# Two places for the normed input of a product, chosen by its distance from the weights modulo 256 bytes

**Profile.** One profiled execution on the slowest core, in us unless ns is written; L12 is line 12 of the kernel. 1 busy time (PEld: TensorE's weight loads), 2 busy tenths in 40 slices (PEclk: granted clock), 3 DMA queues, 4 the chain that ended last, 5 costly groups with the idle time before them and its releaser, 6 DMA issues.

```text
span 1523.3 us, 21865 instructions
## 1 busy us (share of the span) xinstructions
PE 1437.8 (94%) x8677; PEld 1234.8 (81%) x8680; DVE 1117.7 (73%) x1818; ACT 770.9 (51%) x1064; POOL 71.2 (5%) x82
## 2 busy tenths in 40 slices
PE   4899979999999999999999999999998899999998
PEld 4888756899878889777899888756786688799987
DVE  6798867799687757666886665999986765566653
ACT  3765656455444645444655434556556644344442
POOL 0000000000000000000000002730011000000000
PEclk8999999999999999999999999999999999999999
DMA  9866533698787543335666655333335343245551
GB/s 385 328 232 265 222 131 116 255 369 357 231 327 286 194 152 139 139 119 203 231 249 243 209 211 194 140 111 121 128 138 186 111 156 128 101 156 188 194 194 56
DMA packets 47252, 300.66 MB, mean 197 GB/s; under 512 B 8880, under 2 KB 9136, under 8 KB 12208
## 3 DMA queue, kind: packets, MB, share of 16 engines
q1 hardware_dynamic: 39984, 283.52, 50.1%
q0 software_dynamic: 1568, 8.39, 1.4%
q10 hardware_dynamic: 5600, 7.36, 1.4%
HBM read 295.03 MB, written 4.21 MB: 196 GB/s over the span
## 4 chain that ended last, share of the span: by engine, by line
PE 51%; DVE 21%; ACT 8%; issue 7%; PEld 6%; DMA 5%; PEldq 1%; SPq 0%; ACTq 0%; DVEq 0%
PE ps L1071 22%; PE ps L1063 18%; DVE ring_at_lo L1391 7%; PEld ps L1063 6%; ACT w_hi L1377 4%; DMA ring_at<-stream 4%; PE ps L1126 2%; DVE ring_at L1240 1%; PE ps L2696 1%; DVE arena_at L2267 1%; PE ps L1101 1%; DMA mask_bits<-masks 1%; DVE arena_at L3276 1%; DMA gain_rows<-arena_at 1%; DVE arena_at L3285 1%
## 5 line engine op out<-in xcount | busy, mean ns | idle before, releaser
L1391 DVE TENSOR_TENSOR ring_at_lo<-ring_at,w_hi 128x2048 fp32r<-128x2048 f32 x210 | 477.2, 2275 | 165.8 <-ACT w_hi L1377 165.1
L1377 ACT ACTIVATE w_hi<-ring_at 128x2048 fp32r<-128x2048 f32 x210 | 397.1, 1898 | 181.0 <-PE ps L1063 105.9
L1063 PE MATMUL ps<-w_hi,arena_at_lo 128*128 128x512 f32 x1104 | 301.3, 395 | 7.0 <-DVEq L4580 4.7
L1063 PEld LDWEIGHTS ps<-w_hi,arena_at_lo 128*128 128x128 f32 x1104 | 204.9, 188 | 50.0 <-DVEq L4580 5.1
L1071 PE MATMUL ps<-h_hi,w_hi 128*128 128x256 f32 x1344 | 221.6, 286 | 10.7 <-DVE ring_at_lo L1391 7.7
L1071 PE MATMUL ps<-h_hi,ring_at_lo 128*128 128x256 f32 x1344 | 212.8, 280 | 0.0
L1071 PE MATMUL ps<-hT_at_lo,w_hi 128*128 128x256 f32 x1344 | 212.6, 280 | 0.0
L1071 PEld LDWEIGHTS ps<-h_hi,w_hi 128*128 128x128 f32 x1344 | 184.6, 189 | 18.1 <-issue 11.1
L1071 PEld LDWEIGHTS ps<-h_hi,ring_at_lo 128*128 128x128 f32 x1344 | 182.2, 188 | 0.0
L1071 PEld LDWEIGHTS ps<-hT_at_lo,w_hi 128*128 128x128 f32 x1344 | 181.8, 188 | 0.0
L1063 PE MATMUL ps<-ring_at_lo,arena_at_lo 128*128 128x512 f32 x552 | 170.9, 391 | 0.0
(11 more groups left out here) (466 smaller groups left out, 1631.5 us busy)
## 6 DMA issues: line engine op xcount, KB each, us to landing
ring_at<-stream SPq DMA_DIRECT2D x266, 1024.0 KB, 4.9
arena_at_lo<-kept_hi POOLq DMA_DIRECT2D x4, 1024.0 KB, 7.8
arena_at<-bias ACTq DMA_DIRECT2D x4, 768.0 KB, 6.6
arena_at<-gain_rows ACTq DMA_DIRECT2D x4, 512.0 KB, 9.4
kept<-arena_at POOLq DMA_DIRECT2D x4, 512.0 KB, 4.7
arena_at<-kept ACTq DMA_DIRECT2D x2, 1024.0 KB, 6.1
x_res<-x SPq DMA_DIRECT2D x1, 1024.0 KB, 11.7
arena_at<-mem POOLq DMA_DIRECT2D x1, 1024.0 KB, 13.4
```

The costliest lines, as they stand in the source:

```text
L1063: mm = pe.matmul(k.ps[:, bank + t, :], x_tile(f, slice(t * P, (t + 1) * P)), w, start=first and n == 0, stop=last and n == 2)
L1377: act.activation(k.w_hi[:, r % HI, 0:n, :], k.ring[:, c % RING, 0:n, :], ACT.Identity).then_inc(k.hi_done, 1)
L1391: dve.tensor_tensor(k.w_lo[:, c % RING, 0:n, :], k.ring[:, c % RING, 0:n, :], k.w_hi[:, r % HI, 0:n, :].bitcast(F32), ALU.subtract).then_i ...
```

**Old kernel.**

| What | Value |
|---|---|
| Median of three runs | 1521.36 us (1520.67 to 1528.76) |
| The profiled execution's own time | 1525.1 us |
| Its span in the trace | 1523.3 us |
| TensorE matmuls busy | 1437.8 us, 94% |
| TensorE weight loads busy (overlap the matmuls) | 1234.8 us, 81% |
| VectorE busy | 1117.7 us, 73% |
| ScalarE busy | 770.9 us, 51% |
| Mean granted TensorE clock | 0.992 |

**Computes.**

```python
h = modulate(rmsnorm(x, norm_g[layer, 0]), sh1, sc1)      # layers 0 and 1
proj = h @ w_in                                           # in0: 5,696 columns used; in1: 6,176
...
u = jnp.square(jax.nn.relu(h @ mlp_w1[layer])) @ mlp_w2[layer]   # up0/up1: 4,096 columns; down0/down1
...
h = rmsnorm_2(x, norm_mix[l]); proj = h @ w_in[l]         # in2, in2_gate (layer 2)
x = x + merged @ w_out[l]                                 # mix_out
x = x + cross_attention(rmsnorm_2(x, norm_x[l]), ...)     # xq is the query product
x = x + swiglu(rmsnorm_2(x, norm_ffn[l]), ...)            # gate_up: 5,632 columns; swi_down
```

**Patch.** Two overlapping places in wider buffers.

The three buffers get 32 more floats in each partition, and a product's input is laid at offset 0 or at offset 32 floats (128 bytes). The gap of 16 floats ahead of `h_hi` goes, and `hT` starts at the same phase as the ring. Place 1 (128 bytes from the weights modulo 256) is the default; place 0 (0 bytes) is taken for in1 and for in2 with in2_gate.

```diff
+PHASE = 32
...
-        sb("high_gap", [P, 16])
-        self.h_hi = sb("h_hi", [P, KD, TOK], F32R)
+        high = sb("h_hi", [P, KD * TOK + PHASE], F32R)
...
-        sizes = (("ring", 64, [P, RING, CK, CN]), ("hT", 128, [P, KD, TOK]), ("arena", 64, [P, ARENA]))
+        sizes = (("ring", 64, [P, RING, CK, CN]), ("hT", 64, [P, KD * TOK + PHASE]), ("arena", 64, [P, ARENA]))
...
-        self.hT, self.h_lo = views["hT"], views["hT_lo"]
+        tiles = lambda t, at: t[:, at:at + KD * TOK].rearrange("p (f t) -> p f t", t=TOK)
+        self.inputs = [tuple(tiles(t, at) for t in (views["hT"], high, views["hT_lo"])) for at in (0, PHASE)]
+        self.place_input(1)
...
+    def place_input(self, n):
+
+        self.hT, self.h_hi, self.h_lo = self.inputs[n]
...
@@ class Join: its writes go to the views held when it was made
+        self.hi, self.lo = k.h_hi, k.h_lo
-            act.activation(k.h_hi[:, f, :], self.full[:, f, :], ACT.Identity,
+            act.activation(self.hi[:, f, :], self.full[:, f, :], ACT.Identity,
...
@@ around in1
+    k.place_input(0)
     join = Join(k, post, mods[1][:, 1, :], mods[1][:, 0, :], region(k, post.at_row).take(1, TOK)[:, 0, :],
...
+    k.place_input(1)
```

More of the change, by code:

```diff
@@ L427, in __init__ @@
         self.ring, self.w_lo = views["ring"], views["ring_lo"]
-        self.hT, self.h_lo = views["hT"], views["hT_lo"]
+        tiles = lambda t, at: t[:, at:at + KD * TOK].rearrange("p (f t) -> p f t", t=TOK)
+        self.inputs = [tuple(tiles(t, at) for t in (views["hT"], high, views["hT_lo"])) for at in (0, PHASE)]
+        self.place_input(1)
         self.arena, self.arena_lo = Arena(views["arena"]), views["arena_lo"]
         self.cond_row = self.arena.t[:, ARENA - D:ARENA]
-        self.hT_operand = Operand(self.hT[:, :, :], self.h_hi[:, :, :], self.h_lo[:, :, :])
         self.hi_done, self.lo_done = self.sem("weights_hi"), self.sem("weights_lo")
@@ L1672, in low @@
             dve.wait_ge(*m["turned_hi"].at(f + 1))
-            hi = k.h_hi[:, f, :].bitcast(F32)
+            hi = self.hi[:, f, :].bitcast(F32)
             if self.shift is None:
-                ins = dve.tensor_tensor(k.h_lo[:, f, :], self.full[:, f, :], hi, ALU.subtract)
+                ins = dve.tensor_tensor(self.lo[:, f, :], self.full[:, f, :], hi, ALU.subtract)
             else:
-                ins = dve.scalar_tensor_tensor(k.h_lo[:, f, :], self.full[:, f, :], self.shift[:, f:f + 1], hi,
+                ins = dve.scalar_tensor_tensor(self.lo[:, f, :], self.full[:, f, :], self.shift[:, f:f + 1], hi,
                                                ALU.add, ALU.subtract)
```

**After the run.** The kernel needs nearly the same time, 0.46% more.

The changed kernel is slower. Its median is 1534.89 us (14 runs, 1531.51 to 1537.35); the kernel before had 1527.99 us in the same comparison (14 runs, 1520.67 to 1537.09). The ratio is 1.0046, with a 95% interval of 1.0031 to 1.0061: some 7 us. The profiled execution took 1533.11 us at a mean granted clock of 0.987, with a span of 1531.3 us. (The kernel before had 1525.1 us, 0.992 and 1523.3 us in its own.)

What follows compares the result with a forecast made beforehand. TensorE's matmul pace was taken to bound the kernel where TensorE sets the pace. Gains of 4.4 us (token) and 6 us (feature), some 10 of 1521, gave 1511 us, in 8 of 10 cases between 1499 and 1523 us.

Steps and rivals of the forecast that it cites:

- The token gain: in1 and in2 with in2_gate at distance zero: token passes some 0.015 us cheaper, 2.9 and 1.5 us, 4.4 us together.
- granted clock of 1.00 in its stretches: Windows of down1 and up1, TensorE 100% busy: clock 1.00 in both, so the pace itself differs; no time counted for clock.
- The step that failed: up1, xq and gate_up at 128 bytes: 504 passes from 0.468 to 0.450 us, 9 us, counted as 6 us gain.
- The rival that it named: up1, xq, gate_up: 128 bytes worst, 504 passes 0.018 us dearer, 9 less 4.4 us, 1526 us; no chance of its own.
- The base: Whole kernel before the change: taken as 1521 us, from which some 10 us were subtracted.

**Why the prediction was wrong.**

The change puts the normed input of in0, up0, up1, xq and gate_up at 128 bytes from the weights, and that of in1, in2, in2_gate and mix_out at 0 bytes; before, all were at 64. The forecast was 1511 us, 10 us faster than 1521; the measured ratio is 1.0046, 7 us slower.

**Main cause: the feature products lose at 128 bytes.** These are the products in which the weights are stationary and the input moves, four matmuls to a pass. With the 128 bytes alone, and 64 for the rest, the kernel took 1534.75 us against 1530.20, a ratio of 1.0035 (1.0015 to 1.0054), at the same mean clock (0.9885 and 0.988). The span times the mean granted clock, a rough measure of the time at full clock, rose by 5.5 us. With the feature products put back to 64 bytes, and 0 kept for the others, the ratio fell from 1.0046 to 1.001. So the 128 bytes make some 0.0035 of the 0.0046. Two terms seen in the traces come near the 5.5 us; that they are the whole of it is argued. A pass is slower by 0.003 us than the usual pace at 64 bytes (0.474 instead of 0.471 us; 322 to 323 matmuls in a window of 38 us instead of 325), some 2 us over up0, up1 and gate_up. (in0 has 0.476 instead of 0.471 us, for its 192 passes up to 1 us more.) And at 64 bytes a product sometimes runs most of an execution at the faster pace of 0.453 us a pass (338 matmuls in such a window): in each of five traces with these products at 64 bytes, exactly one of up1 (twice), xq (twice) and gate_up (once) did, worth 192, 48 or 264 passes times 0.018 us, so 3.5, 0.9 or 4.8 us, 2.7 on average. In three traces at 128 bytes none did. That five traces stand for all runs is an estimate; in two of them dummy matmuls stood right ahead of up1, and these are the two in which up1 was fast.

**The token gain was right in direction and is given back by the clock.** In a token pass the input is stationary and the weights move, two matmuls to a pass. The prediction read distance 0 as 0.015 us cheaper for it. It is cheaper by nearly that: in mix_out a pass fell from 0.467 to 0.453 us. The prediction counted 2.9 us for in1 and 1.5 for in2 with in2_gate. From the start of its first weight load to that of its last in1 took 174.7 us at 0 bytes and 176.2 at 64 (trace with 128 bytes for the other products), 1.5 us less: its token stretches gave 2.1 us, and 0.8 went back in its 96 feature passes, not priced, which went from 0.471 to 0.480 us (median start to start). In both traces of the kernel before in1 took 177.7 us, but there the clock was at its lower level for a while behind a pause (granted 0.57 and 0.69 in a window of 4 us). in2 gave some 0.6 to 1 us, though its length varies by 1.5 us or more among traces at one distance, and mix_out, not counted, 0.5. With distance 0 alone the kernel gained 2.7 us by span times clock, and with the pauses filled 4.5, against the 4.4 of the prediction. Without the filling its mean clock fell from 0.988 to 0.9855, and its time stayed (ratio 1.001, 0.9986 to 1.0035).

**The clock wasn't in the sum.** The prediction took the granted clock of 1.00 in its stretches for that of the whole. The mean clock of the changed kernel's runs is 0.986 against 0.988 and 0.989 of the kernel before (19 and 29 runs of other comparisons), so the time lost to the lower level (span times one minus clock) is 21.4 instead of 16.4 to 18.3 us. Of the 7 us, that is 3 to 5; the paces, loss and gain together, are the other 2 to 3 (span times clock of 1511.8 against 1509.1 and 1509.4). In its trace the clock fell to 1.2 GHz after pauses of TensorE of 2.5 and 3.0 us (in front of up1, in in2) and in the cross attention. It does so in the kernel before too, in other places from one trace to the next. With dummy matmuls in five such pauses the changed kernel came out nearer to the kernel before (ratio 1.003 instead of 1.0046) where the kernel before lost (1.0021), and 0.6 us were left between them. The Trainium skill, in "TensorE: Matmul & The Clock Gate", Part 1, "What's actually happening", says that the clock gate has two states and is set by how busy TensorE has been; the rows agree, with 0.51 and 1.00 in neighbouring stretches. Why distance 0 goes with the lower mean clock isn't settled: in the trace with the 128 bytes alone, whose runs kept 0.9885, the pause in front of up1 was 2.9 us, longer than in the changed kernel's, and the clock stayed at its upper level behind it (four matmuls in 1.20 us instead of 2.07).

**The step that failed** is "if it brings feature products from 0.468 to 0.450 us, ... I count about two thirds of that gain": a distance without a row was given the pace that token products have at distance 0, cut by a third, as a gain of 6 us. The runs show a loss of 5.5 us in its place, with passes of 0.474 us and, in three traces, none of 0.453. The rival that it named, that 128 bytes is the worst distance, was nearer in direction, though it priced a pass at 0.018 us more and the traces show 0.003; at 0 bytes the feature passes are worse still (0.480 us). The clock, at nothing in the sum, is the second term that was missing. The trace of before held the warning: in xq, at the very same 64 bytes, a pass took 0.454 us, with 91 matmuls in a window of 10 us, while up1 and gate_up had 0.471 (a second trace of the same kernel had 0.471 in xq, with 87 in such a window). A pace that varies at one distance is no property of the distance alone.

In the first trace of before, xq (busy, count, clock, DMA share, GB/s):

```profile
1264.00:1274.00 10.00, 10.00 (x91) 1.00 0.54 210
```

The base, too, was low: 1521.36 us of three runs became 1527.99 of 14, so the upper end of the range, 1523 us, lay below the kernel before itself. The ratio, not the absolute time, carries the judgement.

**What to carry to other kernels.**

Where the operands' addresses set a pace, token and feature products (moving weights, moving input) have to be measured each by itself, at each distance: 0 bytes was the best distance for the one and the worst of three for the other. A pace read from one trace can be one of two that the same code has; read it in all products of the same form and in a second trace before building a sum on it. And where TensorE pauses now and then, a gain of 3 us in 1,530 is only kept if the mean granted clock is kept: compare it over all runs, beside the times.

**What the runs showed of the hardware.**

The same instructions ran at paces up to 6% apart, of which the address alone makes 2 to 3%: feature passes of 1,024 moving columns took 0.480 us at 0 bytes from the weights modulo 256, 0.474 to 0.476 at 128, and 0.471 or 0.453 at 64; token passes 0.453 to 0.458 at 0, 0.463 at 128 (in in0) and 0.467 at 64. These are medians from start to start over a product in the traces. The Trainium skill, in "TensorE: Matmul & The Clock Gate", Part 2, "Step-by-step: what each phase is for", says that the streamed operand and the weight load have independent read ports, so that loading the next weights doesn't take read bandwidth from the running matmul. By that one wouldn't expect the distance between the two to matter; here it did, and the measurement decides. What in the chip makes the difference, no run here shows.

The two paces at 64 bytes were not expected. In xq of the first trace of before, weight loads began every 117 to 119 ns for the first two input tiles. Behind four other matmuls ahead of the third tile, and a step of 121 ns, they began every 113 to 114 ns for as long as the first part of xq lasted. In the trace with the 0 bytes alone the pace changed at the same place; but four such matmuls stand ahead of the second tile too, and left it as it was. The pace held until the next wait, so it looks like a matter of how the weight loads and the matmuls happen to fall against each other; that is argued from two traces and wasn't tested.
